# The first keys and queries of attention computed inside the forward scan, its V copied out by VectorE

**Profiler page.** How to read it: one execution, slowest core, us unless ns; L and a number is a source line. 1 busy time by engine, 2 the same in 40 slices (tenths; PEclk the granted TensorE clock), 3 DMA queues, 4 the chain that set the end, 5 groups by cost and what they waited for, 6 DMA issues and landing times.

```text
span 700.6 us, 12750 instructions; the slowest of 8 cores (692.2 to 700.6 us)
## 1 busy us (share of the span) xinstructions
PE 602.1 (86%) x3735; PEld 292.7 (42%) x3735; DVE 474.9 (68%) x1114; ACT 475.9 (68%) x725; POOL 322.1 (46%) x339
## 2 busy tenths in 40 slices
PE   0443889886778999997799999999999999999994
PEld 0332444643434555553344434443344333334441
DVE  2846944347765647776388768876887666657887
ACT  1200574644646556565699999999999999984554
POOL 5000000043333532123245466666777777746997
PEclk9996899879999999999799999999999999999998
DMA  8997633040009430003890011001100210001333
GB/s 189 183 146 217 163 57 65 3 90 0 1 1 157 28 61 1 2 2 37 96 203 31 0 61 32 32 1 60 31 31 30 61 62 31 0 1 60 123 151 150
DMA packets 32754, 46.47 MB, mean 66 GB/s; under 512 B 9232, under 2 KB 23568, under 8 KB 32496
## 3 DMA queue, kind: packets, MB, share of 16 engines
q1 hardware_dynamic: 16816, 31.52, 15.8%
q0 software_dynamic: 15872, 14.14, 13.9%
HBM read 50.37 MB, written 8.39 MB: 84 GB/s over the span
## 4 chain that ended last, share of the span: by engine, by line
PE 49%; ACT 1%; issue 1%; DVE 1%; DVEq 0%; ACTq 0%
PE pair L1346 19%; PE pair L1362 17%; PE pair L1386 7%; PE pair L1330 2%; ACT PT L1419 1%; PE pair L1384 1%; PE pair L1321 1%; PE pair L1316 1%; PE pair L1311 1%; DVEq L1133 0%; DVE st6o L1563 0%; DVE Q L1487 0%; ACT Vp L1130 0%; ACT Kh L1409 0%; DVE qnT L1548 0%
## 5 line engine op out<-in xcount | busy, mean ns | idle before, releaser
L1419 ACT ACTIVATE PT<-pair 128x1024 bf16<-128x1024 f32 x288 | 277.5, 1021 | 14.9 <-PE pair L1346 12.4
L1362 PE MATMUL pair<-PT,Vp 128*128 128x512 bf16 x576 | 171.4, 379 | 0.3 <-ACT PT L1419 0.3
L1346 PE MATMUL pair<-Q,Kh 128*128 128x512 bf16 x288 | 86.7, 383 | 2.6 <-DVE Q L1487 2.2
L1346 PE MATMUL pair<-Q,Kn 128*128 128x512 bf16 x288 | 85.4, 377 | 0.5 <-ACT PT L1419 0.2
L1362 PEld LDWEIGHTS pair<-PT,Vp 128*128 128x128 bf16 x576 | 55.5, 97 | 69.7 <-issue 2.1
L892 ACT ACTIVATE Cs<-Cst,Et 128x129 bf16<-128x129 f32 x128 | 41.1, 394 | 55.6 <-DVE Cst L973 55.6
L696 POOL TENSOR_TENSOR Vw<-Vtm,wt 128x516 bf16<-128x516 bf16 x36 | 37.6, 1048 | 72.9 <-PE pair L820 72.0
L785 PE MATMUL pair<-uT,WBb 128*128 128x512 bf16 x256 | 61.7, 385 | 0.0
L1386 PE MATMUL pair<-wout,ycatT 128*128 128x512 bf16 x256 | 60.5, 379 | 0.0
L278 PE MATMUL pair<-uT,rope 128*128 128x512 bf16 (+1 forms) x160 | 38.5, 403 | 15.7 <-ACT xmT L429 10.8
L1509 DVE RECIPROCAL rden<-rden 128x512 f32<-128x512 f32 x15 | 50.1, 3343 | 0.0
(11 more groups left out here) (242 smaller groups left out, 1159.2 us busy)
## 6 DMA issues: line engine op xcount, KB each, us to landing
extra<-x SPq DMA_DIRECT2D x8, 512.0 KB, 8.3
ycatT<-w_ada POOLq DMA_DIRECT2D x4, 1024.0 KB, 28.4
out<-rope SPq DMA_DIRECT2D x8, 512.0 KB, 2.8
uT<-x SPq DMA_DIRECT2D x7, 512.0 KB, 4.3
out<-qnT SPq DMA_DIRECT2D x7, 512.0 KB, 2.7
Kh<-x SPq DMA_DIRECT2D x6, 512.0 KB, 12.2
qnT<-x SPq DMA_DIRECT2D x4, 512.0 KB, 4.9
WBb<-w_in POOLq DMA_DIRECT2D x2, 1024.0 KB, 8.6
```

What stands on the lines that cost most here:

```text
L1346: m = eng.matmul(SC[g % 2][:, 512 * k:512 * k + 512], lhsT=Kp[hp % 2][a][:, kt * 128:kt * 128 + 128], rhs=Qp[P % 2][a][:], start=True, sto ...
L1362: m = eng.matmul(ACC[a], lhsT=Vp[hp % 2][:, kt, 64 * a:64 * a + 128], rhs=PT[g % 3][:, k, :], start=(kt == 0), stop=(kt == NT - 1))
L1419: eng.activation(out=PT[n % 3][:].rearrange("p k t -> p (k t)"), in_=SC[n % 2][:], func=AF.Exp, scale=ATT_SCALE).then_inc(a_exp, 1)
```

**Starting point.**

| what | value |
|---|---|
| time, three runs | 698.88, 700.8 and 746.96 us; median 700.8 us |
| the profiled execution | 702.14 us, span 700.6 us on the slowest core |
| spans of the 8 cores | 692.2 to 700.6 us |
| TensorE matmul busy | 602.1 us (86%) |
| VectorE, ScalarE, GpSimd busy | 474.9, 475.9, 322.1 us |

**Computes.**

```python
def mla_project(q_a, kv_a, k_r, g_qa, w_qb, g_kva, w_kvb):
    b, t, _ = q_a.shape
    q = (rms_norm(q_a, g_qa) @ w_qb).reshape(b, t, H_A, DN_A + DR_A)
    kv = (rms_norm(kv_a, g_kva) @ w_kvb).reshape(b, t, H_A, DN_A + DV_A)
    return q[..., :DN_A], q[..., DN_A:], kv[..., :DN_A], k_r, kv[..., DN_A:]
...
        s = jnp.einsum('bqhd,bkhd->bhqk', qn_i, kn) + jnp.einsum('bqhr,bkr->bhqk', qr_i, kr)
        p = jax.nn.softmax(s.astype(jnp.float32) * scale, axis=-1).astype(v.dtype)
        return jnp.einsum('bhqk,bkhd->bqhd', p, v)
...
def mixer_output(att, z_a, h_cell, o_m, xc, z_m, mh_g, skip, w_out):
    b, _, t, _ = h_cell.shape
    hb = jax.nn.sigmoid(o_m) * h_cell.transpose(0, 2, 1, 3).reshape(b, t, W_B).astype(o_m.dtype)
    hb = layer_norm(hb.reshape(b, t, H_B, DH_B)).reshape(b, t, W_B) * mh_g + skip * xc
    y_a = att * jax.nn.silu(z_a)
    y_b = hb * jax.nn.silu(z_m)
    return jnp.concatenate([y_a, y_b], axis=-1) @ w_out
...
    qr = rope2d(qr, cos[:, None], sin[:, None])
    kr = rope2d(kr, cos, sin)
    att = block_attention(qn, qr, jnp.concatenate([kn_c, kn], axis=1),
                          jnp.concatenate([kr_c, kr], axis=1), jnp.concatenate([v_c, v], axis=1))
...
    h_f, _ = mlstm_chunkwise(q, k, vm, *gf, st_f)
    h_b, _ = mlstm_chunkwise(*map(flip_t, (q, k, vm, *gb)), st_b)
    y = mixer_output(att, z_a, h_f + flip_t(h_b), o_m, xc, z_m, mh_g, skip, w_out)
    h_new = layer_norm(ALPHA * h + gate * y) * ln_g + ln_b
```

**Modification.**

- Five `k` tasks and the first `qn` and `qr` of attention become projections `ak`, `aqn` and `aqr`, put into the last list of projections of the scan block from its 17th place on, every third place. VectorE copies out one half of each `ak` and ScalarE the other; VectorE empties `aqn` and `aqr` into `Q0`, which is now allocated ahead of the scans.
- GpSimd's eight copies in `wq` move from the start of attention into the scans.
- The `v` tasks of head pair 0 are copied out by VectorE alone, and stand at steps 0 (two) and 2 (three), no longer all at step 2.
- ScalarE begins attention with one exponential of 128x1 into `warm`.
- The store of the gate moves into the scan block; two broadcasts of rows are issued ahead of the copies into `Kn`; the load of `wout` is issued after `mix1` of group 1, no longer at the start.
- `prep` leaves group 0 out, does three in groups 1 and 2, and two in each later group.

```diff
--- before.py
+++ after.py
@@ -109,6 +109,7 @@
     wq = sb("wq", [128, 2, 4, 256], BF16)
     wkv = sb("wkv", [128, 2, 8, 64], BF16)
     rope2 = sb("rope2", [128, T_LAT])
+    Q0 = [sb("Q0%d" % a, [128, 512], BF16) for a in range(2)]
     sm = ExitStack()
     Ktm = sbx(sm, "Ktm", [128, NT, 4, 128], BF16)
     Vtm = sbx(sm, "Vtm", [128, NT, 4, 130], BF16)
@@ -601,14 +602,18 @@
     projB = [("za", b, f) for b in range(1, 5) for f in range(4)]
     projC = [(kind, b, f) for kind, b in (("om", 1), ("om", 2), ("zm", 1), ("zm", 2), ("om", 3), ("om", 4), ("zm", 3), ("zm", 4))
              for f in range(4)]
+    first = [("ak", b, 0) for b in range(5)] + [("aqn", 1, 0), ("aqr", 1, 0)]
+    for i, task in enumerate(first):
+        projC.insert(17 + 3 * i, task)
     projs = projA + projB + projC
-    cost = {"stk": 1, "stq": 2}
+    cost = {"stk": 1, "stq": 2, "ak": 1, "aqn": 2, "aqr": 2}
     costs = [cost.get(kind, 4 if b == 0 else 8) for kind, b, f in projs]
     pfree, np_ = [], {"a": 0, "v": 0}
     for kind, b, f in projs:
-        w = "v" if kind == "kr" else "a"
-        np_[w] += 1
-        pfree.append((w, np_[w]))
+        mine = ("a", "v") if kind == "ak" else ("v",) if kind in ("kr", "aqn", "aqr") else ("a",)
+        for w in mine:
+            np_[w] += 1
+        pfree.append((mine[-1], np_[mine[-1]]) if kind != "ak" else ("av", (np_["a"], np_["v"])))
     pno = {k: g for g, k in enumerate(projs)}
 
     def plan():
@@ -648,7 +653,9 @@
 
     d_rope = [sem("d_rope%d" % a) for a in range(2)]
     d_watt = sem("d_watt")
+    d_gsc = sem("d_gsc")
     d_wom, d_wzm = sem("d_wom"), sem("d_wzm")
+    p_wq = sem("p_wq")
     d_wq, d_wkv = [sem("d_wq%d" % i) for i in range(4)], sem("d_wkv")
     d_rope2, d_kr = [sem("d_ropeb%d" % i) for i in range(4)], sem("d_kr")
     a_tab, v_tab, t_tab = sem("a_tab"), sem("v_tab"), sem("t_tab")
@@ -674,6 +681,7 @@
         def _(eng):
             for a in range(2):
                 eng.dma_start(out=rope[64 + 32 * a:96 + 32 * a, :], in_=rope_d[a]).then_inc(d_rope[a], 16)
+            eng.dma_start(out=gate_d.rearrange("(c p) -> p c", p=128), in_=ada[:, 16:24, 0], allow_slow_non_contiguous=True).then_inc(d_gsc, 16)
             e = Eng(eng)
             e.wait_ge(v_nrm, n_q(4))
             for i in range(4):
@@ -736,6 +744,12 @@
                     if n == len(projA) + len(projB) + 1:
                         e.wait_ge(t_pj, len(projA) + len(projB))
                         eng.dma_start(out=WBb[:], in_=win_v[:, :, C_ZM:C_ZM + 512]).then_inc(d_wzm, 16)
+                    if n == len(projA) + len(projB) + 12:
+                        for c in range(2):
+                            e.wait_ge(d_wq[2 * c + 1], 32)
+                            W = wq[:, c, :, 128:256].rearrange("p t (a s n) -> p t a s n", a=2, s=2)
+                            for to, fr in SWAP:
+                                eng.tensor_copy(out=W[:, :, :, 1, to:to + 8], in_=W[:, :, :, 0, fr:fr + 8]).then_inc(p_wq, 1)
                     if 0 <= n - len(projA) - 3 < 10:
                         attention_weights(n - len(projA) - 3)
 
@@ -757,13 +771,32 @@
                 bk = PB[g % 2]
                 if g >= 2:
                     w, val = pfree[g - 2]
-                    e.wait_ge(a_pj if w == "a" else v_pj, val)
+                    if w == "av":
+                        e.wait_ge(a_pj, val[0])
+                        e.wait_ge(v_pj, val[1])
+                    else:
+                        e.wait_ge(a_pj if w == "a" else v_pj, val)
                 if kind in ("stk", "stq"):
                     e.wait_ge(v_set, 2)
                     e.wait_ge(p_sq, n_sq(b) + (1 if kind == "stk" else 3))
                     for c in ((2,) if kind == "stk" else (0, 1)):
                         m = eng.matmul(bk[:, 0:N], lhsT=(onesk if kind == "stk" else onesq)[:], rhs=sq[:, c, 0:N], start=c in (0, 2),
                                        stop=c in (1, 2))
+                    m.then_inc(t_pj, 1)
+                    return
+                if kind == "ak":
+                    e.wait_ge(d_wkv, 32)
+                    e.wait_ge(v_nrm, n_q(4))
+                    eng.matmul(bk[:, 0:N], lhsT=wkv[:, 0, 0:2, :].rearrange("p a n -> p (a n)"), rhs=kvnT[:, t0:t0 + N], start=True,
+                               stop=True).then_inc(t_pj, 1)
+                    return
+                if kind in ("aqn", "aqr"):
+                    lo = 0 if kind == "aqn" else 128
+                    for k in range(4):
+                        e.wait_ge(d_wq[k], 32)
+                    e.wait_ge(p_wq, 8)
+                    for c in range(2):
+                        m = eng.matmul(bk, lhsT=wq[:, c, 0, lo:lo + 128], rhs=qnT[:, c, 0:512], start=(c == 0), stop=(c == 1))
                     m.then_inc(t_pj, 1)
                     return
                 if kind == "om":
@@ -850,9 +883,12 @@
                 kind, b, f = projs[g]
                 t0, N = BLOCKS[b]
                 bk = PB[g % 2]
-                if kind == "kr":
+                if kind in ("kr", "aqn", "aqr"):
                     return
                 e.wait_ge(t_pj, g + 1)
+                if kind == "ak":
+                    eng.activation(out=Kh[1][0:64, t0:t0 + N], in_=bk[64:128, 0:N], func=AF.Copy).then_inc(a_pj, 1)
+                    return
                 if kind in ("kv", "q"):
                     c = 2 if kind == "kv" else f
                     e.wait_ge(v_nrm, n_kv(b - 1) if kind == "kv" else n_q(b - 1))
@@ -944,6 +980,21 @@
                     e.wait_ge(v_pj, pfree[g][1])
                     eng.tensor_tensor(out=Kh[0][64:96, t0:t0 + N], in0=rtm[0][64:96, :], in1=rtm[1][64:96, :],
                                       op=ALU.add).then_inc(v_rope, 1)
+                elif kind == "ak":
+                    e.wait_ge(t_pj, g + 1)
+                    eng.tensor_copy(out=Kh[0][0:64, t0:t0 + N], in_=bk[0:64, 0:N]).then_inc(v_pj, 1)
+                elif kind == "aqn":
+                    e.wait_ge(t_pj, g + 1)
+                    eng.tensor_copy(out=Q0[0][0:64, :], in_=bk[0:64, :])
+                    eng.tensor_copy(out=Q0[1][0:64, :], in_=bk[64:128, :]).then_inc(v_pj, 1)
+                elif kind == "aqr":
+                    e.wait_ge(t_pj, g + 1)
+                    for i in range(4):
+                        e.wait_ge(d_rope2[i], 16)
+                    for a in range(2):
+                        r = slice(64 * a, 64 * a + 64)
+                        m = eng.tensor_tensor(out=Q0[a][64:128, :], in0=bk[r, :], in1=rope2[r, 0:512], op=ALU.mult)
+                    m.then_inc(v_pj, 1)
                 elif kind == "stk":
                     e.wait_ge(a_rst, 1 if b == 0 else 2 * b)
                     eng.scalar_tensor_tensor(out=kvnT[:, t0:t0 + N], in0=raw[:, 2, 0:N], scalar=vecs[:, V_GKVA:V_GKVA + 1],
@@ -1018,7 +1069,8 @@
     gate_t = uT[:, :, T_ALL - 256:T_ALL].bitcast(F32)
     sa = ExitStack()
     Kn = [sbx(sa, "Kn%d" % i, [128, T_ALL], BF16) for i in range(2)]
-    Qp = [[sbx(sa, "Q%d%d" % (i, a), [128, 512], BF16) for a in range(2)] for i in range(2)]
+    Qp = [Q0, [sbx(sa, "Q1%d" % a, [128, 512], BF16) for a in range(2)]]
+    warm = sbx(sa, "warm", [128, 1])
     Vp = [sbx(sa, "Vp%d" % i, [128, NT, 192], BF16) for i in range(2)]
     PT = [sbx(sa, "PT%d" % i, [128, 2, 512], BF16) for i in range(3)]
     rden = sbx(sa, "rden", [128, 512])
@@ -1056,20 +1108,16 @@
 
     aux = []
     steps = []
+    preps = 0
 
     def add(kind, *k):
         steps.append(("aux", len(aux)))
         aux.append((kind,) + k)
 
-    for i in range(5):
-        add("k", 0, i)
-    add("qn", 0, 0)
-    add("qr", 0, 0)
     for g in range(18 * 16 + 2):
         P, r = g // 18, g % 18
-        if g == 2:
-            for i in range(5):
-                add("v", 0, i)
+        for i in ((0, 1), (), (2, 3, 4))[g] if g < 3 else ():
+            add("v", 0, i)
         if P < 16:
             steps.append(("score", g))
         if g >= 2:
@@ -1095,21 +1143,18 @@
                 steps.append(("mix3", P))
             if r == 15:
                 steps.append(("mix4", P))
-            if r in (5, 12) and 2 * P + r // 12 < 31:
-                steps.append(("prep", 2 * P + r // 12))
+            if r in ((), (5, 9, 12), (5, 9, 12))[P] if P < 3 else r in (5, 12) and preps < 31:
+                steps.append(("prep", preps))
+                preps += 1
     add("mix", 15)
     steps.append(("div", 15))
     ano = {k: i for i, k in enumerate(aux)}
 
-    vdone, adone = [], []
-    for k in aux:
-        first = k[0] in ("k", "v") and k[1] == 0
-        vdone.append((vdone[-1] if vdone else 0) + (not (first and k[0] == "v")))
-        adone.append((adone[-1] if adone else 0) + first)
+    vdone = list(range(1, len(aux) + 1))
 
     d_wout, d_kn, t_out = sem("d_wout"), sem("d_kn"), sem("t_out")
     HS = [slice(0, 512), slice(512, 1024)]
-    d_gsc, d_gate, d_gA, d_brow = sem("d_gsc"), sem("d_gate"), sem("d_gA"), sem("d_brow")
```

(48 more changed lines are left out.)

**Effect.** The kernel now needs 0.85% less time.

The changed kernel takes 694.65 us (median of eight runs), the kernel before 700.82 us in the same comparison: a ratio of 0.9915, 95% interval 0.9903 to 0.9927, so 0.85% faster. One of the eight runs of each kernel (734 and 747 us) fell into a slower state of the chip and is left out of the ratio. The profiled execution took 694.81 us, its slowest core a span of 693.3 us.

A forecast was written before the change was run, and what follows sets the result against it. TensorE (59.73 of 60 us) and ScalarE (57.88) bound attention after the third exponential; TensorE nearly fills the scans. Sum: 700.8 - 11.8 + 2.8 = 691.8, taken as 691.5 us, range 687.5 to 696.0.

The forecast's parts named there:

- The start of attention: Start of attention: ScalarE runs dry; after the change its third exponential starts near 330.7, not 342.48, removing 11.8 us.
- The price in the forward scan: Scans, where TensorE is busy 19.12 of 20 us: the moved work and its waits add 2.8 us.
- 1.8 us for the nine matmuls: Scans: five key matmuls and four for q, at 0.43 us a pair, cost 1.8 us.
- 1 us for all waits: Scans: short tasks upset the two PSUM banks and VectorE gets some 6 us more to do; 1 us in all.
- the alternative that I had named for the losing side: Scans: VectorE's extra 6 us shows, 0.7 us bank wait per inserted task, attention saves about 6; 707 us, slower chance 0.02.
- What lies off the path: Later preparation, later weights and the earlier rows: claimed to lie off the path, with no term in the sum.

**Why the time fell by 6.2 us where 9.3 were forecast.**

The prediction was 691.5 us (687.5 to 696.0) and the kernel took 694.65: the direction and the range hold, the gain was put half as large again as it is, because the price was put too low: 2.8 us, where the slowest core paid 6.5. Step by step:

**The start of attention: right.** The claim was that ScalarE runs dry there, that its third exponential would come 11.8 us earlier, and that the whole would show at the end, since TensorE and ScalarE are both full from then on. The stretch from VectorE's first instruction of attention to the last exponential shrank from 300.0 us (median of the cores) to 288.1. Both parts work: in the kernel before, V's copies moved to VectorE (with the early exponential) took it to 298.0 us; the changed kernel with V's copies back on ScalarE had 290.5 to 292.1 us. So V brought 2 to 4 us of it, and the keys and q, with the smaller moves that no run takes apart, 8 to 10 us. The output stage takes 73.3 us on the slowest core of both kernels, so nothing is given back behind it.

**The price in the forward scan: mis-sized.** I took 1.8 us for the nine matmuls that move there (at 0.43 us a pair they are 1.9) and 1 us for all waits. From its first masked score to the start of attention the forward scan grew from 72.62 to 77.1 us on every core, 4.5 us, though the plan had also moved one projection of 1.9 us from there into the backward scan. On core 0, whose trace holds more of the matmuls than that of the slowest core, TensorE was busy for 69.6 us of it before and 71.2 after, and idle for 3.0 and 5.9 us. So the idle time grew by 2.9 us, not 1, and copies of ScalarE that TensorE waits for make 2.9 us there, where the kernel before has no such wait. The matmuls were dearer as well: as the trace has it, a key's one takes up to 0.38 us and a q task's two 0.59, about 3 us for the seven tasks. By chunks, the stretch at the end that holds the q tasks grew from 14.27 to 17.2 us; the 1.5 us ahead of it are five keys less one projection. The waits of TensorE for ScalarE in this stretch, on the changed kernel's slowest core (for whom, total us, times, longest; on core 0 the three sums are 1.7, 1.0 and 0.2):

```profile
PE pair L818 <- ACT uT L912: 1.8, 2, 1.0
PE pair L805 <- ACT uT L907: 1.4, 3, 0.8
...
PE pair L790 <- ACT uT L907: 0.3, 1, 0.3
```

One of them in the timeline, and behind it the same place in the kernel before:

```profile
314.56 1.89 PE L818 MATMUL pair<-uT,WBb 128*128 128x512 bf16 x8
...
316.47 1.28 ACT L928 ACTIVATE Cs<-Cst,Et 128x129 bf16<-128x129 f32 x4 [1.05 <-DVE Cst L1024]
...
316.96 0.59 PE L799 MATMUL pair<-qnT,wq 128*128 128x512 bf16 x2
...
317.66 0.57 ACT L912 ACTIVATE uT<-pair 128x512 bf16<-128x512 f32 x1
...
318.38 1.89 PE L818 MATMUL pair<-uT,WBb 128*128 128x512 bf16 x8 [0.82 <-ACT uT L912]
...
320.59 0.69 DVE L1015 TENSOR_TENSOR S0m<-pair,tri_b 128x512 bf16<-128x512 f32 x1 [0.34 <-PE pair L837]
```

```profile
314.77 1.28 ACT L892 ACTIVATE Cs<-Cst,Et 128x129 bf16<-128x129 f32 x4 [1.46 <-DVE Cst L973]
...
315.32 1.89 PE L785 MATMUL pair<-uT,WBb 128*128 128x512 bf16 x8
...
315.96 0.57 ACT L876 ACTIVATE uT<-pair 128x512 bf16<-128x512 f32 x1
...
317.50 1.89 PE L785 MATMUL pair<-uT,WBb 128*128 128x512 bf16 x8
```

The q task (L799) fills one of two banks in 0.6 us and the next projection (L818) wants the other at once. That one has been full since 316.45, but ScalarE begins to empty it only at 317.66, since it must first write the scaled state (`Cs`), which waits for VectorE. In the kernel before, the copy also stands behind `Cs` (315.96), but a full projection of 1.9 us runs beside it, and TensorE waits for no copy of ScalarE in the forward scan. The chunk becomes one ring through three engines: VectorE's state, ScalarE's `Cs`, its copy, the projection, the scores, VectorE again. It takes 5.94 us where 4.59 is usual. The Trainium skill ("PSUM — Partial Sum Buffer", section "Engine vs sequencer instructions") says that the queue of ScalarE is strictly first in, first out; the trace agrees, the copy starting as `Cs` ends, 1.2 us after `Cs` began.

For the keys the order is most of the price, and not the work: with the new tasks' costs at 0 in the plan, keys come to stand first in a chunk, and such a chunk takes 5.94 us like that of a q task; in the changed kernel, with the key one place later, behind the second projection, it takes 4.94 to 5.13. With those costs the forward scan took 79.64 us. For the q tasks no place was cheap: one place later the forward scan stayed at 77.05 us, now waiting for VectorE's masking behind the q copies (1.1 us in two waits); behind the state step it took 76.2 us, waiting 0.32 and 0.44 us for the bank that q itself fills. Of the 2.95 us that they cost, 0.9 went with the place. So the alternative that I had named for the losing side, 0.7 us of bank wait at a task, was the true mechanism for some of the tasks, and the term of 1 us was an average over chunks that I hadn't followed.

**The backward scan: not foreseen.** The prediction has no term for the backward scan. But the plan deals out projections in proportion to the sum of costs, and 9 more units (542 for 533) moved six of them one chunk ahead there and one more into this stretch from the forward scan. In the profiled executions, the backward scan took 103.5 to 104.7 us on 21 of the 32 cores of the four kernels with this dealing (the changed kernel, and it with V's copies on ScalarE or with q elsewhere in its chunks), and on none of the 32 cores of four in which `q21` kept its old chunk (the kernel before, it with V's copies moved, and the changed kernel with the new tasks' costs at 0 or with q back in attention); there it never passed 102. So the new dealing is what brings these slower cores. With q back in attention three of the six stayed moved, so these three don't make it by themselves. The stages from 160 to 210 us, first of core 4 of the changed kernel, then of core 6 of the kernel before (stretch, TensorE, its weight loads, VectorE, ScalarE, GpSimd, granted clock, DMA share, GB/s):

```profile
160.00:170.00 10.00, 6.85 (x54) 3.78 (x54) 6.65 (x20) 4.77 (x12) 3.10 (x3) 1.00 0.11 18
170.00:180.00 10.00, 6.46 (x45) 4.10 (x45) 6.90 (x15) 5.41 (x13) 3.10 (x3) 0.83 0.01 2
180.00:190.00 10.00, 7.46 (x43) 3.47 (x42) 5.52 (x16) 3.32 (x8) 3.01 (x3) 0.83 0.00 0
190.00:200.00 10.00, 6.71 (x50) 3.71 (x50) 8.32 (x20) 5.98 (x15) 2.11 (x4) 0.90 0.00 1
200.00:210.00 10.00, 8.61 (x58) 4.62 (x57) 6.48 (x15) 4.31 (x10) 5.10 (x5) 0.93 0.01 2
```

```profile
160.00:170.00 10.00, 5.46 (x38) 2.78 (x38) 6.95 (x15) 3.96 (x9) 2.26 (x3) 1.00 0.00 0
170.00:180.00 10.00, 8.77 (x70) 5.18 (x71) 8.20 (x22) 6.34 (x15) 3.90 (x4) 1.00 0.01 2
180.00:190.00 10.00, 7.17 (x56) 3.86 (x54) 6.64 (x18) 4.73 (x13) 4.76 (x5) 1.00 0.00 1
190.00:200.00 10.00, 7.28 (x46) 3.89 (x47) 6.92 (x19) 5.22 (x12) 1.37 (x2) 0.83 0.01 2
200.00:210.00 10.00, 7.02 (x58) 4.03 (x57) 7.45 (x18) 4.34 (x12) 4.78 (x5) 1.00 0.00 1
```

A mean of 0.83 or 0.90 is a stretch spent partly at 2.4 and partly at 1.2 GHz. The changed kernel's core was partly at the lower level in four of these five stretches, the other core in one. On three other cores of the changed kernel, with the same order of tasks, the backward scan took 100.5 to 100.6 us at the same mean clock of 0.95 (the four cores at 103.8 us had 0.93 to 0.95); there the clock fell between 150 and 180 us and was 1.00 from 180 on. So the projection that moved here doesn't make the 2 us by itself, nor does the amount of time at the lower clock; the level goes with where in the stage the clock falls. Why it falls there, and on which cores, stays open. The time counts the slowest core, and it was one with 103.9 us.

**What lies off the path: right.** Weights and preparation later, rows and the gate's store earlier: from the third exponential on, attention takes what it took (284.8 and 284.9 us), and so does the output stage (73.3), to 0.1 us on the slowest cores.

So the main cause of the outcome: 12.0 us won at the start of attention, of which 4.5 us are paid in the forward scan and 2.0 us in the backward scan on the slowest core, 5.5 us left by these marks and 6.2 us measured. Between the two slowest cores the stage ahead of the scans gave another 1.9 us (152.7 to 150.9), but it varies over the cores by 6 to 9 us in either kernel, so the 0.7 us left over can't be put down to the change. The prediction had 2.8 us for both prices.

**What to carry to other kernels.**

Filling a gap from a stage that looks full can cost more than the moved work, here 4.5 us where 2.8 were counted: price it by the waits of the chunk into which each task falls. Where tasks share two banks, a short task between two long ones can take away the time in which the first one's copy was hidden; look at what stands ahead of that copy on its engine. And when a plan deals out work in proportion to costs, a new task can move the tasks everywhere: compare the order in the stages that the change doesn't name.

**What the runs showed of the hardware.**

The forward scan takes the same time on all eight cores to 0.1 us (77.08 to 77.13 us), while the backward scan of the same kernel has two levels, 99.2 to 100.6 and 103.8 to 103.9 us. The granted clock was 1.00 in every stretch of the forward scan; in the backward scan it lay between 0.66 and 1.00 in stretches of 10 us and fell at different times on different cores of one kernel. At the start of attention, from 320 to 340 us, the kernel before (first line) ran at a clock of 0.74 with TensorE busy for 12.82 of 20 us, the changed one at 1.00 with 16.95:

```profile
320.00:340.00 20.00, 12.82 (x64) 5.49 (x62) 10.96 (x29) 9.68 (x17) 7.63 (x18) 0.74 0.66 57
```

```profile
320.00:340.00 20.00, 16.95 (x111) 8.68 (x112) 12.81 (x35) 11.78 (x18) 5.27 (x9) 1.00 0.38 82
```

With the gap closed TensorE stayed at 2.4 GHz there, which I had not put into the sum; what that is worth by itself no run shows.
